# Another written-out order of four stages: opening and retention of layer 1, attention, output and closing of layer 2

### What is the reference?

```
hn = _rms_norm(x, norm_w)
proj = einsum('btd,de->bte', hn, w_in)         # split into q, k, v, gates, ...
ro, ret_new = _retention(rope(r_q), rope(r_k) / 8, r_v, ret_s)
ret_out = _head_norm(ro) * silu(r_g)
mh, c, n, m = _mlstm(m_q, m_k / 8, m_v, ig, lf, ml_c, ml_n, ml_m)
ml_out = _head_norm(mh * sigmoid(m_o)) * silu(m_g)
sy = gelu(_s5(s_u, ...)); s5_out = sy * sigmoid(sy @ w_glu) * silu(s_g)
xa = softmax(a_q @ mem_k.T / 8) @ mem_v;  xa_out = xa * silu(a_g)
y = x + concat([ret_out, ml_out, s5_out, xa_out]) @ w_out
# after both layers: y = _rms_norm(y, final_norm_w), for prompt and sample alike
```

### Which lines change?

Three of the eight tuples are replaced by other permutations of the same steps: `ORDER_OPEN` (layer 1, from the first norm to the end of retention), `ORDER_ATT1` (layer 2, attention) and `ORDER_OUT1` (layer 2, output and final norm). No step is added or dropped. Some steps are split by engine at another place than before, and `xv` 6 and 7, `s5_out` of block 3 and `xa_av` of block 3 go from the end of the attention stage into the output stage. The core of the diff:

```diff
 ORDER_OPEN = (
-    ('norm_a', 0, 0), ('norm_b', 0, 0), ('p_qk', 0, 0, 0, 0), ('p_qk', 0, 0, 0, 1), ('p_gate', 0, 0, 0, 0), ('prep', 0), ('norm_a', 0, 1),
-    ('p_gate', 0, 0, 0, 1), ('p_rv', 0, 0, 0, 0), ('p_rv', 0, 0, 0, 1), ('p_rv', 0, 0, 0, 2), ('p_rv', 0, 0, 0, 3), ('norm_b', 0, 1), ('x_sc', 0, 0, 0, 0),
-    ('p_qk', 0, 0, 1, 0), ('s5d', 0), ('x_sc', 0, 0, 0, 1), ('p_qk', 0, 0, 1, 1), ('norm_a', 0, 2), ('norm_b', 0, 2), ('p_rv', 0, 0, 1, 0),
-    ('x_tr', 0, 0, 0), ('x_av', 0, 0, 0), ('p_rv', 0, 0, 1, 1), ('x_st', 0, 0, 0, 0), ('p_rv', 0, 0, 1, 2), ('s5_in', 0, 0), ('p_rv', 0, 0, 1, 3),
-    ('x_inter', 0, 0, 0, 'A'), ('x_st', 0, 0, 0, 1), ('p_gate', 0, 0, 1, 0), ('s5c', 0, 0), ('p_gate', 0, 0, 1, 1), ('x_inter', 0, 0, 0, 'P'),
-    ('x_sqr', 0, 0, 0), ('s5_in', 0, 1, 'P'), ('x_sc', 0, 0, 1, 0), ('p_qk', 0, 0, 2, 0), ('x_sc', 0, 0, 1, 1), ('norm_a', 0, 3), ('p_qk', 0, 0, 2, 1),
-    ('s5_in', 0, 1, 'A'), ('x_tr', 0, 0, 1), ('norm_b', 0, 3), ('x_av', 0, 0, 1), ('p_rv', 0, 0, 2, 0), ('s5t', 0), ('p_rv', 0, 0, 2, 1), ('norm_s', 0, 'V'),
-    ('x_st', 0, 0, 1, 0), ('norm_s', 0, 'PA'), ('x_var', 0, 0, 0), ('p_rv', 0, 0, 2, 2), ('p_rv', 0, 0, 2, 3), ('s5c', 0, 1), ('x_st', 0, 0, 1, 1),
...
+    ('norm_a', 0, 0), ('norm_b', 0, 0), ('p_qk', 0, 0, 0, 0), ('p_qk', 0, 0, 0, 1), ('p_gate', 0, 0, 0, 0), ('prep', 0), ('p_gate', 0, 0, 0, 1),
+    ('norm_a', 0, 1), ('norm_b', 0, 1), ('p_rv', 0, 0, 0, 0), ('p_rv', 0, 0, 0, 1), ('p_rv', 0, 0, 0, 2), ('p_rv', 0, 0, 0, 3), ('x_sc', 0, 0, 0, 0),
+    ('p_qk', 0, 0, 1, 0), ('s5d', 0), ('p_qk', 0, 0, 1, 1), ('x_sc', 0, 0, 0, 1), ('norm_a', 0, 2), ('norm_b', 0, 2), ('p_rv', 0, 0, 1, 0),
+    ('x_tr', 0, 0, 0), ('p_rv', 0, 0, 1, 1), ('x_av', 0, 0, 0), ('s5_in', 0, 0), ('x_st', 0, 0, 0, 0), ('p_rv', 0, 0, 1, 2), ('p_rv', 0, 0, 1, 3),
+    ('x_inter', 0, 0, 0, 'A'), ('x_st', 0, 0, 0, 1), ('p_gate', 0, 0, 1, 0), ('p_gate', 0, 0, 1, 1), ('s5c', 0, 0), ('x_inter', 0, 0, 0, 'P'),
+    ('x_sqr', 0, 0, 0), ('x_sc', 0, 0, 1, 0), ('s5_in', 0, 1, 'P'), ('p_qk', 0, 0, 2, 0), ('norm_a', 0, 3), ('x_sc', 0, 0, 1, 1), ('p_qk', 0, 0, 2, 1),
+    ('s5_in', 0, 1, 'A'), ('s5t', 0), ('norm_b', 0, 3), ('x_tr', 0, 0, 1), ('x_av', 0, 0, 1), ('p_rv', 0, 0, 2, 0), ('p_rv', 0, 0, 2, 1), ('norm_s', 0, 'V'),
+    ('x_st', 0, 0, 1, 0), ('consts', 0), ('norm_s', 0, 'PA'), ('x_var', 0, 0, 0), ('p_rv', 0, 0, 2, 2), ('p_rv', 0, 0, 2, 3), ('x_st', 0, 0, 1, 1),
+    ('s5c', 0, 1), ('s5c', 0, 2), ('s5_in_s', 0), ('s5c', 0, 3), ('x_fin', 0, 0, 0), ('p_gate', 0, 0, 2, 0), ('x_inter', 0, 0, 1), ('x_sqr', 0, 0, 1),
...
 )
 
 ORDER_ATT1 = (
-    ('xa_sc', 1, 0, 0), ('xa_q', 1, 1, 0), ('xa_sc', 1, 0, 1), ('xk', 1, 0), ('ms', 1, 5, 'A'), ('xa_av', 1, 0, 0), ('xa_g', 1, 1, 0), ('s5_out', 1, 0, 0),
-    ('xa_g', 1, 1, 1), ('ms', 1, 5, 'PV'), ('s5_out', 1, 0, 1), ('xk', 1, 1), ('xk', 1, 2), ('xk', 1, 3), ('xa_q', 1, 1, 1), ('xa_sc', 1, 1, 0),
-    ('xa_av', 1, 0, 1), ('ms', 1, 6), ('xa_q', 1, 2, 0), ('xk', 1, 4), ('xa_sc', 1, 1, 1), ('ms', 1, 9, 'P'), ('xa_av', 1, 1, 0), ('ms', 1, 9, 'AV'),
-    ('xk', 1, 5), ('ms', 1, 7, 'PV'), ('xa_g', 1, 2, 0), ('xk', 1, 6), ('xa_g', 1, 2, 1), ('s5_out', 1, 1, 0), ('xk', 1, 7), ('s5_out', 1, 1, 1, 'PA'),
-    ('xm', 1), ('xa_q', 1, 2, 1), ('s5_out', 1, 1, 1, 'V'), ('xa_sc', 1, 2, 0), ('ms', 1, 7, 'A'), ('xp', 1), ('xa_av', 1, 1, 1), ('xa_q', 1, 3, 0),
-    ('xn', 1), ('xa_sc', 1, 2, 1), ('xa_av', 1, 2, 0), ('s5_out', 1, 2, 0), ('xa_g', 1, 3, 0), ('xt', 1), ('xv', 1, 0), ('xv', 1, 1), ('s5_out', 1, 2, 1),
-    ('xa_g', 1, 3, 1), ('ms', 1, 8), ('xa_q', 1, 3, 1, 'V'), ('xv', 1, 2), ('xa_q', 1, 3, 1, 'P'), ('xa_sc', 1, 3, 0), ('xv', 1, 3), ('xv', 1, 4),
-    ('xa_av', 1, 2, 1), ('xa_sc', 1, 3, 1), ('xa_av', 1, 3, 0), ('s5_out', 1, 3, 0), ('xv', 1, 5), ('xv', 1, 6), ('xv', 1, 7), ('s5_out', 1, 3, 1),
+    ('xa_sc', 1, 0, 0), ('ms', 1, 5, 'A'), ('xa_q', 1, 1, 0), ('xa_sc', 1, 0, 1), ('xk', 1, 0), ('xa_av', 1, 0, 0), ('xa_g', 1, 1, 0), ('xa_g', 1, 1, 1),
+    ('s5_out', 1, 0, 0), ('s5_out', 1, 0, 1), ('ms', 1, 5, 'P'), ('xk', 1, 1), ('xk', 1, 2), ('xk', 1, 3), ('xk', 1, 4), ('xa_q', 1, 1, 1),
+    ('ms', 1, 5, 'V'), ('xa_sc', 1, 1, 0), ('xa_av', 1, 0, 1), ('xa_q', 1, 2, 0), ('xa_sc', 1, 1, 1, 'A'), ('xk', 1, 5), ('ms', 1, 6),
+    ('xa_sc', 1, 1, 1, 'P'), ('xa_av', 1, 1, 0), ('ms', 1, 9), ('xa_g', 1, 2, 0), ('xa_g', 1, 2, 1), ('ms', 1, 7, 'PV'), ('s5_out', 1, 1, 0), ('xk', 1, 6),
+    ('xk', 1, 7), ('s5_out', 1, 1, 1, 'P'), ('xm', 1), ('xa_q', 1, 2, 1), ('s5_out', 1, 1, 1, 'AV'), ('xa_sc', 1, 2, 0), ('xa_av', 1, 1, 1),
+    ('ms', 1, 7, 'A'), ('xa_q', 1, 3, 0), ('xp', 1), ('xa_sc', 1, 2, 1), ('xn', 1), ('xa_av', 1, 2, 0), ('s5_out', 1, 2, 0), ('xa_g', 1, 3, 0), ('xt', 1),
+    ('xv', 1, 0), ('ms', 1, 8), ('xv', 1, 1), ('s5_out', 1, 2, 1, 'PA'), ('xv', 1, 2), ('xa_g', 1, 3, 1), ('xa_q', 1, 3, 1), ('xa_sc', 1, 3, 0),
+    ('xa_av', 1, 2, 1, 'PA'), ('xv', 1, 3), ('xa_av', 1, 2, 1, 'V'), ('xv', 1, 4), ('xa_sc', 1, 3, 1), ('xv', 1, 5),
 )
 
 ORDER_OUT1 = (
-    ('out', 1, 0, 0), ('out', 1, 0, 1), ('xe', 1), ('norm_a', 2, 0), ('out_s', 1), ('xa_av', 1, 3, 1), ('out', 1, 1, 0), ('norm_b', 2, 0), ('out', 1, 1, 1),
-    ('norm_s', 2), ('out', 1, 2, 0), ('norm_a', 2, 1), ('norm_b', 2, 1), ('out', 1, 2, 1), ('norm_a', 2, 2), ('outh', 0, 0), ('norm_b', 2, 2),
-    ('outh', 0, 1), ('norm_ah', 0), ('outh', 1, 0), ('norm_bh', 0), ('outh', 1, 1), ('norm_ah', 1), ('norm_bh', 1),
+    ('out', 1, 0, 0), ('xv', 1, 6), ('s5_out', 1, 2, 1, 'V'), ('xv', 1, 7), ('s5_out', 1, 3, 0), ('xa_av', 1, 3, 0), ('out', 1, 0, 1), ('xe', 1),
+    ('norm_a', 2, 0), ('out_s', 1), ('out', 1, 1, 0), ('xa_av', 1, 3, 1), ('norm_b', 2, 0), ('out', 1, 1, 1), ('norm_s', 2), ('out', 1, 2, 0),
+    ('norm_a', 2, 1), ('s5_out', 1, 3, 1), ('norm_b', 2, 1), ('out', 1, 2, 1), ('norm_a', 2, 2), ('outh', 0, 0), ('norm_b', 2, 2), ('outh', 0, 1),
+    ('outh', 1, 0), ('norm_ah', 0), ('norm_bh', 0), ('outh', 1, 1), ('norm_ah', 1), ('norm_bh', 1),
 )
 
 
```

More of the change, by code:

```diff
@@ L242 @@
[L242 to L249, removed]
@@ L250 @@
-    ('x_st', 0, 0, 3, 1), ('p_mo', 0, 1, 0, 0), ('s5c', 0, 7), ('p_mo', 0, 1, 0, 1), ('x_fin', 0, 0, 2), ('s5c', 0, 8), ('x_inter', 0, 0, 3, 'A'),
-    ('p_gate', 0, 1, 0, 0), ('x_inter', 0, 0, 3, 'P'), ('p_gate', 0, 1, 0, 1), ('x_sqr', 0, 0, 3),
+    ('norm_a', 0, 0), ('norm_b', 0, 0), ('p_qk', 0, 0, 0, 0), ('p_qk', 0, 0, 0, 1), ('p_gate', 0, 0, 0, 0), ('prep', 0), ('p_gate', 0, 0, 0, 1),
+    ('norm_a', 0, 1), ('norm_b', 0, 1), ('p_rv', 0, 0, 0, 0), ('p_rv', 0, 0, 0, 1), ('p_rv', 0, 0, 0, 2), ('p_rv', 0, 0, 0, 3), ('x_sc', 0, 0, 0, 0),
@@ new lines @@
+    ('s5_in', 0, 1, 'A'), ('s5t', 0), ('norm_b', 0, 3), ('x_tr', 0, 0, 1), ('x_av', 0, 0, 1), ('p_rv', 0, 0, 2, 0), ('p_rv', 0, 0, 2, 1), ('norm_s', 0, 'V'),
+    ('x_st', 0, 0, 1, 0), ('consts', 0), ('norm_s', 0, 'PA'), ('x_var', 0, 0, 0), ('p_rv', 0, 0, 2, 2), ('p_rv', 0, 0, 2, 3), ('x_st', 0, 0, 1, 1),
+    ('s5c', 0, 1), ('s5c', 0, 2), ('s5_in_s', 0), ('s5c', 0, 3), ('x_fin', 0, 0, 0), ('p_gate', 0, 0, 2, 0), ('x_inter', 0, 0, 1), ('x_sqr', 0, 0, 1),
+    ('s5_in', 0, 2), ('s5_in', 0, 3), ('p_gate', 0, 0, 2, 1), ('x_sc', 0, 0, 2, 0), ('p_qk', 0, 0, 3, 0), ('x_sc', 0, 0, 2, 1), ('rs', 0, 0),
@@ new lines @@
+    ('p_qk', 0, 0, 3, 1), ('x_tr', 0, 0, 2), ('p_rv', 0, 0, 3, 0), ('x_av', 0, 0, 2), ('rs', 0, 1), ('rs', 0, 2, 'AV'), ('x_st', 0, 0, 2, 0),
+    ('p_rv', 0, 0, 3, 1), ('memkv', 0), ('x_var', 0, 0, 1), ('x_st', 0, 0, 2, 1), ('p_rv', 0, 0, 3, 2), ('s5c', 0, 4), ('p_rv', 0, 0, 3, 3),
+    ('x_fin', 0, 0, 1), ('p_gate', 0, 0, 3, 0), ('rs', 0, 2, 'P'), ('rs', 0, 3, 'PV'), ('x_inter', 0, 0, 2), ('p_gate', 0, 0, 3, 1), ('rs', 0, 3, 'A'),
+    ('x_sqr', 0, 0, 2), ('rs', 0, 4), ('p_mf', 0, 1, 0), ('x_sc', 0, 0, 3, 0), ('p_mq', 0, 1, 0, 0, 'P'), ('rs', 0, 5), ('x_sc', 0, 0, 3, 1),
@@ new lines @@
+    ('p_mq', 0, 1, 0, 0, 'A'), ('p_mi', 0, 1, 0), ('rs', 0, 6), ('x_tr', 0, 0, 3), ('p_mq', 0, 1, 0, 1), ('p_me', 0, 1, 0), ('x_av', 0, 0, 3), ('rs', 0, 7),
+    ('p_mk', 0, 1, 0, 0), ('p_mk', 0, 1, 0, 1), ('x_st', 0, 0, 3, 0), ('s5c', 0, 5), ('x_var', 0, 0, 2), ('p_mv', 0, 1, 0, 0), ('p_mv', 0, 1, 0, 1),
+    ('s5c', 0, 6), ('p_mo', 0, 1, 0, 0), ('p_mo', 0, 1, 0, 1, 'A'), ('x_st', 0, 0, 3, 1), ('s5c', 0, 7), ('x_fin', 0, 0, 2), ('x_inter', 0, 0, 3, 'A'),
+    ('p_mo', 0, 1, 0, 1, 'P'), ('s5c', 0, 8), ('p_gate', 0, 1, 0, 0), ('x_sqr', 0, 0, 3), ('x_inter', 0, 0, 3, 'P'), ('p_gate', 0, 1, 0, 1),
```

### What did one profiled run look like?

How to read it: one execution, slowest core, us unless ns; L and a number is a source line. 1 busy time by engine, 2 the same in 40 slices (tenths; PEclk the granted TensorE clock), 3 DMA queues, 4 the chain that set the end, 5 groups by cost and what they waited for, 6 DMA issues and landing times.

```text
span 993.0 us, 19665 instructions; the slowest of 8 cores (984.0 to 993.0 us)
## 1 busy us (share of the span) xinstructions
PE 795.7 (80%) x6972; PEld 399.9 (40%) x6972; DVE 669.7 (67%) x1378; ACT 464.7 (47%) x740; POOL 116.5 (12%) x165
## 2 busy tenths in 40 slices
PE   1679696868879788669999897786887888967895
PEld 0335362434435433214445454343443443322453
DVE  1678868768898775415673789776989767553376
ACT  3245533533555567633243143463454656763232
POOL 1001000054210101101010000005411011010000
PEclk9989898878999999869999897798998989998898
DMA  9965228200010549998996275200001074994285
GB/s 206 268 201 65 85 72 165 46 9 2 1 23 2 135 143 94 169 251 120 349 204 199 87 132 104 42 5 10 2 1 23 2 186 102 121 212 170 86 254 173
DMA packets 86895, 112.11 MB, mean 113 GB/s; under 512 B 10192, under 2 KB 57488, under 8 KB 85776
## 3 DMA queue, kind: packets, MB, share of 16 engines
q1 hardware_dynamic: 56544, 72.67, 25.5%
q0 software_dynamic: 30256, 38.18, 23.6%
HBM read 105.32 MB, written 26.91 MB: 133 GB/s over the span
## 4 chain that ended last, share of the span: by engine, by line
PE 49%; DVE 20%; DMA 15%; issue 9%; ACT 5%; DVEq 1%; SPq 0%; POOL 0%; ACTq 0%; POOLq 0%
PE ps L747 21%; PE ps L1131 10%; DMA o_smlc<-s_wch 6%; DMA s_F<-cv 6%; DVE s_wch L1666 5%; PE ps L753 4%; DVE s_F L1666 3%; PE ps L777 2%; DMA s_wch<-w_in 2%; DMA s_hnT<-xT 1%; ACT L1316 1%; DVE s_ET L1666 1%; DVE s_mix L1674 1%; PE ps L879 1%; DVE s_wch L2258 1%
## 5 line engine op out<-in xcount | busy, mean ns | idle before, releaser
L747 PE MATMUL ps<-s_hnT,s_wch 128*128 128x512 bf16 x1536 | 386.3, 406 | 24.9 <-DVE s_hnT L1674 13.8
L747 PEld LDWEIGHTS ps<-s_hnT,s_wch 128*128 128x128 bf16 x1536 | 150.1, 103 | 222.4 <-issue 82.6
L1316 ACT ACT_TABLE_LOAD x81 | 103.9, 1283 | 2.5 <-PEq L361 1.1
L1666 DVE TENSOR_TENSOR s_F<-ps,s_F 128x512 f32<-128x512 f32 x72 | 46.4, 685 | 77.6 <-ACT s_F L1564 40.6
L1131 PE MATMUL ps<-s_mix,s_wch 128*128 128x512 bf16 x336 | 84.2, 382 | 3.3 <-ACT s_vr L1321 1.8
L753 PE MATMUL ps<-s_wch,s_hnT 128*128 128x260 bf16 (+1 forms) x512 | 65.7, 282 | 10.9 <-DVE s_wch L1666 5.5
L753 PEld LDWEIGHTS ps<-s_wch,s_hnT 128*128 128x128 bf16 x512 | 49.9, 101 | 24.8 <-issue 14.7
L1321 ACT ACTIVATE s_vr<-ps 128x260 bf16<-128x260 f32 (+1 forms) x48 | 29.4, 623 | 64.6 <-PE ps L753 54.4
L1321 ACT ACTIVATE s_F<-ps 128x512 f32<-128x512 f32 (+1 forms) x64 | 36.6, 600 | 38.9 <-PE ps L1067 21.3
L1666 DVE TENSOR_TENSOR s_ET<-ps,s_kf 128x512 bf16<-128x512 f32 x64 | 41.1, 683 | 16.6 <-PE ps L879 15.3
L1131 PEld LDWEIGHTS ps<-s_mix,s_wch 128*128 128x128 bf16 x336 | 32.7, 98 | 44.2 <-issue 6.3
(11 more groups left out here) (343 smaller groups left out, 1347.2 us busy)
## 6 DMA issues: line engine op xcount, KB each, us to landing
s_wch<-w_in POOLq DMA_DIRECT2D x12, 1024.0 KB, 12.1
s_F<-c_rope SPq DMA_DIRECT2D x7, 1024.0 KB, 9.1
s_xb<-xT SPq DMA_DIRECT2D x3, 2048.0 KB, 21.8
s_hnT<-xT SPq DMA_DIRECT2D x2, 2048.0 KB, 16.4
s_xb<-ck POOLq DMA_DIRECT2D x8, 512.0 KB, 5.5
s_F<-cv POOLq DMA_DIRECT2D x8, 512.0 KB, 27.6
s_mix<-cv POOLq DMA_DIRECT2D x8, 512.0 KB, 22.4
s_wch<-w_out POOLq DMA_DIRECT2D x4, 1024.0 KB, 32.1
```

The costliest lines, as they stand in the source:

```text
L747: ins = e.matmul(ps[:, :], lhsT=wb[:, kt, c0:c0 + 128], rhs=hnT[:, kt, ts(b)], start=(kt == 0), stop=(kt == 7))
L1316: e.preload_act_table_set(home)
L1666: return e.tensor_tensor(out=out, in0=a, in1=b, op=op)
```

### How long did it take before?

| | before |
| --- | --- |
| time, median of 3 | 992.04 us (990.3 to 994.74) |
| the profiled execution | 994.59 us, span of its slowest core 993.0 us |
| TensorE matmul | 795.7 us busy, 80% |
| TensorE weight load | 399.9 us, 40% |
| VectorE | 669.7 us, 67% |
| ScalarE | 464.7 us, 47% |
| GpSimd | 116.5 us, 12% |
| chain that ended last | PE 49%, DVE 20%, DMA 15%, issue 9%, ACT 5% |

### Faster or slower?

The kernel now needs 1.1% less time.

The kernel after takes 983.37 us (median of 7 runs), against 991.52 us for the kernel before on the same chip (7 runs), 8.2 us less. The ratio is 0.9892, 95% interval 0.9857 to 0.9926, so by the ratio the change takes off 10.7 us, give or take 3.4. One of the seven executions after (1052.94 us) had one die at a lower granted clock, and such disturbed executions are left out of every ratio here but not out of the medians.

A forecast was written before the change was run, and what follows sets the result against it. TensorE was taken to set the pace, idling for work other engines could do earlier. Opening 8.5 us (most kept) plus layer 2 tail 4 to 5 us made 13 us, less 2 us for new VectorE waits: 981 us, range 973 to 989.

The forecast's parts named there:

- the norm of block 1 now comes ahead of the v projection: Opening of layer 1: block 1's sum of squares fits TensorE's first idle time, scaling starts near 48; about 5.5 us off.
- the S5 tables: Opening, before the sample norm: tables made earlier in ScalarE's idle time shorten TensorE's 4.95 us wait; counted 3 us.
- Later stages keep the gain: Stages behind the opening: most of its 8.5 us stays, since the waits there hang on events that move along.
- Attention and output of layer 2: Tail: 1.8 and 1.5 us waits removed, about 1 us of the cached-value wait hidden, fewer slow-clock matmuls; 4 to 5 us.
- the lower clock, which I had named: Output of layer 2: `xa_av` of block 3 gets other projections' time, removing some matmuls at the lower clock; not priced separately.
- the transfer of cached values: Layer 2 attention: the 5.9 us wait belongs to a transfer chain order hardly touches; moving one `xa_av` ahead hides about 1 us.
- The 2 us taken off for new waits on VectorE: Whole kernel: some gain comes back as new waits on VectorE, 67% busy; 2 us deducted from 13 us.
- my strongest way to the other side: Late block 3 work delays input loads and output; VectorE holds up TensorE mid-opening; ends at 998 us; chance of slower 0.04.

### Why was the prediction right in its total, and where its terms were off?

The forecast was 981 us, a gain of 11; measured were 983.37 us, with a gain of 10.7 us by the ratio and 8.2 by the medians. The total was right, but in part by luck: one term was too small by 1.7 us and another too large by 2.5. In what follows the opening is layer 1 from its first norm to the end of retention, and the tail is attention and output of layer 2.

- **The main cause: the norm of block 1 now comes ahead of the v projection.** I had said that the sum of squares of block 1 would fit into the time in which TensorE waits for VectorE to centre the v weights, and had priced it at 5.5 us. This happened, and it was larger. In the kernel before, TensorE idled 5.5 us for the centred weights, projected v and only then did the 1.9 us sum from which ScalarE takes the root and VectorE scales block 1. In the mean of the eight cores, q of block 1 started at 54.4 us instead of 61.6, 7.2 us earlier, and the opening ended 7.5 us earlier (196.9 instead of 204.4). With this swap alone taken out of the kernel after, the ratio to before was 0.9972 instead of 0.9892. With this swap alone put into the kernel before, it was 0.9953, the same as with the whole new opening (0.9950). Each ratio has an interval of 0.3%, so the swap is worth 8 us by the first comparison and 5 by the second, and the two agree within that. Part of the size error can be read: I let the scaling of block 1 begin at 48, 3.1 us after the weights were ready at 44.9 (the centring began at 42.46 and took 2.43). In the kernel after it began 2.0 us after they were ready (50.20 and 45.77 plus 2.42), in the kernel before 8.7 us (53.61 and 44.9). The swap is thus worth 6.7 us at this place.
- **The step that failed: the S5 tables, which ScalarE now makes earlier, priced at 3 us.** The wait at the norm of the sample tokens did go, from 4.9 to 0.6 us in the mean of the cores. But right behind it a wait of 4.1 us for VectorE's update of the retention state came up, where there had been none. VectorE scales block 3 for 5.39 us before it can take that update, and it was busy with that in both orders. The sample projection behind it came 2.1 us earlier all the same, and most of that was lost again: the stretch at TensorE's lower granted clock (0.5, which is 1.2 GHz) now stands behind the new wait, 8.0 us of it before the memory projection instead of 2.2, and the same matmuls take 1.6 us longer there. With the tables put back alone, the memory projection moved by 0.4 us and the end of the opening not later at all; the ratio was 0.9894 against 0.9892, too coarse by itself (0.6% either way). The term was worth about half a microsecond. I had looked at who ended TensorE's wait, and neither at what ended last behind it nor at where the clock would fall.
- **Later stages keep the gain.** In the opening this held: TensorE's waits for weight transfers (L747 for `w_in`) stayed at 8.8 us in the mean (9.3 before), though everything came 6.5 us earlier. Over the unchanged stages behind it the waits for transfers decide. The scores of layer 2 came 9.0 us earlier in the kernel after, 5.2 with the new opening alone and 4.8 with the swap alone, and the two kernels with only these edits ended 5 us earlier by their ratios. In these two TensorE waited 6.5 and 7.4 us for cached keys and values in layer 1, against 4.1 before and 1.9 in the kernel after. Whether that is chance of one execution each or comes from the order is open; that these waits hang on events that simply move along, as I had assumed, is not shown.
- **Attention and output of layer 2, priced at 4 to 5 us.** The stretch from the first product with the cached values to the last block's output projection took 76.7 to 77.8 us in the four kernels with the old tail or with the moved steps put back, and 71.1 to 74.0 in the four with the new tail, 4.1 us less in the mean. The cause is the one I gave: the output projection no longer waits for the gate (GLU) of the S5 group and the attention of block 3. Those waits, 3.3 us in the mean of the cores, went, and 1.7 us of waits for VectorE came. Putting the moved steps back brought the 3.3 us again, and the kernel took 0.9958 of the time before instead of 0.9892. In all, TensorE's idle time in the stretch fell by 3.0 us, and its time at the lower clock from 14.7 to 10.8 us, in the mean of four kernels each; the rest of the 4.1 us fits the lower clock, which I had named. By the time alone the tail is not shown: with the new tail alone the ratio was 0.9979 (0.9947 to 1.0011). As for the transfer of cached values, the core that I read (5.9 us) was nearly the worst. The mean of the eight was 3.2, and single cores ranged from 0 to 7.6. It fell to 0.1 in the kernel after, but only to 1.0 to 1.9 in the three other kernels with the new tail, and the three others with the old tail had 1.8 to 2.7. Between the means of the four kernels lie 1.4 us, near the 1 us of the forecast.
- **The 2 us taken off for new waits on VectorE** were too few: 1.7 us came in the tail and 4.1 in the opening. The 4.1 are what my strongest way to the other side had named, VectorE holding up TensorE in the middle of the opening, but they ate the gain of the tables alone.

The new opening alone gave 0.5% and the new tail alone 0.2%, the whole gives 1.1%, with intervals of 0.3% on each. They agree within that. Whether a part of the whole comes only when both halves are there is open.

### What carries over to other kernels?

When an engine works through a written order, look for a wait whose own remedy stands behind it. Here TensorE waited 5.5 us for one input, while a 1.9 us step, which starts a chain of root and scaling over two other engines, stood behind the work that waited. Before pricing a wait, ask which engine's work ends next behind it: if that engine is in an unbroken run, as VectorE was for 5.39 us, the wait mostly changes its name. Shifting a wait to a later place also shifts the stretch at TensorE's lower clock (1.2 GHz) behind it: here 1.6 of 2.1 us went that way. In a program on eight cores, read the wait on all of them before it goes into a sum.

The Trainium skill states in "TensorE: Matmul & The Clock Gate", "Architectural detail: the array is 16× 32×32, not 1× 128×128", that the queues of ScalarE and VectorE are strict FIFOs. The traces agree: in the kernel after the state update, whose matmuls had ended at 96.8 us, began at 102.56, behind 5.39 us of scaling and 1.25 us for the sample tokens.

### What did the runs show of the hardware that was not expected?

The same instructions in the same order take different times between executions, even in the mean of eight cores. From the end of the opening to the first output projection of layer 1, which no kernel of this study changes, the eight profiled executions took 239.8 us (after) to 246.6 us (the norm of block 1 put back), 241.4 in the kernel before. This scatter of 6.8 us is larger than the tail's effect, and it is why single landmarks and waits decide more here than the end time. Nearly all of it is one thing: TensorE's waits for the cached keys and values of layer 1, 1.9 us in the mean of the cores in the kernel after, 4.1 before and 7.6 in the slowest. Without them the stretch took 237.1 to 239.0 us in all eight.

One store of 1 MB (the new mLSTM state of the sample group) took 24.4 to 29.4 us to land on the eight cores of the kernel before, and 22.9 to 28.6 after, beside other transfers. The second half of the output weights and the last four loads of cached values are issued only behind it: on the slowest core of the kernel before it landed at 871.4 us, and the next load was issued at 872.0.

Waiting costs TensorE more than the wait. Here are three stretches of the slowest core of the kernel before; the columns are the stretch, its length, busy time and number of instructions of PE, PEld, DVE, ACT and POOL, then the granted clock, the DMA share and GB/s:

```profile
892.00:896.00 4.00, 0.00 (x0) 0.00 (x0) 0.00 (x0) 0.59 (x2) 0.00 (x0) 0.85 1.02 326
896.00:902.00 6.00, 4.45 (x27) 1.13 (x27) 0.00 (x0) 1.11 (x2) 0.00 (x0) 0.53 1.03 346
902.00:908.00 6.00, 4.27 (x38) 1.37 (x37) 2.96 (x5) 5.88 (x10) 0.00 (x0) 1.00 0.63 218
```

After 4 us without a matmul the granted clock of the next stretch is 0.53 (nearly all of it at 1.2 GHz), and the matmuls of the cached values take 0.60 to 0.63 us there instead of 0.38 to 0.40. The Trainium skill describes in "TensorE: Matmul & The Clock Gate", "What's actually happening", a gate with just these two states, 1.2 GHz after idling and 2.4 GHz when busy; the trace agrees.
